# Expert stage of a hybrid decoder layer: full-width vector work, and TensorE's width choices moved together to the head of the loop body

**Profiler page.** The page is one execution under the profiler, slowest core; times in us unless marked ns, Lnnn a source line. Parts: engine busy times, 40 slices in busy tenths (PEclk is TensorE's granted clock), DMA queues, the critical chain, the costliest instruction groups (busy, mean ns, idle before and its releaser), DMA issues. The chain is left out here.

```text
span 4168.1 us, 56537 instructions
## 1 busy us (share of the span) xinstructions
PE 3476.2 (83%) x21889; PEld 2930.2 (70%) x21890; DVE 1480.8 (36%) x3882; ACT 692.1 (17%) x1505; POOL 335.3 (8%) x459
## 2 busy tenths in 40 slices
PE   7879999889898998989587886777699978688776
PEld 4457777557577584864387885777699978688776
DVE  3425676243533535325422221222123322222222
ACT  2213334121211222212110010000011101010000
POOL 0000000002020110211200000000010000100000
PEclk9975577887777887779698998888899989899888
DMA  2010000100000000015386773667589977677763
GB/s 96 9 43 1 1 1 1 28 16 1 16 1 12 4 1 16 1 55 187 102 261 200 248 231 110 199 197 231 149 270 304 298 230 234 205 244 241 230 186 92
DMA packets 389571, 515.93 MB, mean 124 GB/s; under 512 B 20520, under 2 KB 300744, under 8 KB 389064
## 3 DMA queue, kind: packets, MB, share of 16 engines
q1 hardware_dynamic: 369128, 441.24, 32.4%
q0 software_dynamic: 18496, 63.48, 6.3%
q10 hardware_dynamic: 1440, 4.74, 0.3%
HBM read 471.38 MB, written 38.04 MB: 122 GB/s over the span
## 5 line engine op out<-in xcount | busy, mean ns | idle before, releaser
L490 PE MATMUL x_PU<-x_hT,w 128*128 128x128 f32 (+5 forms) x8192 | 1057.8, 294 | 394.4 <-issue 390.8
L490 PEld LDWEIGHTS x_PU<-x_hT,w 128*128 128x128 f32 x8192 | 1042.2, 199 | 411.0 <-issue 401.3
L523 PE MATMUL x_PY<-x_act_T,x_w 128*128 128x128 f32 (+5 forms) x4096 | 518.9, 285 | 0.1
L523 PEld LDWEIGHTS x_PY<-x_act_T,x_w 128*128 128x128 f32 x4096 | 502.1, 191 | 3.3 <-DVE x_act_T L604 0.2
L566 ACT ACTIVATE x_sig<-x_glu 128x128 f32<-128x128 f32 (+5 forms) x256 | 82.2, 321 | 1743.8 <-DVE x_glu L594 1743.8
L594 DVE TENSOR_SCALAR x_glu<-x_PU,x_bias 128x128 f32<-128x128 f32 (+5 forms) x256 | 93.1, 364 | 727.5 <-PE x_PU L490 708.4
L611 DVE TENSOR_SCALAR x_yT<-x_PY,x_bias 128x128 f32<-128x128 f32 (+5 forms) x256 | 81.5, 360 | 427.8 <-PE x_PY L523 427.8
L667 POOL DMA_INDIRECT out_rows<-x_ysb,x_idx_out x54 | 86.4, 1600 | 1782.0 <-DVE x_ysb L624 1494.3
L1591 PE MATMUL f_PX<-xnT,f_W 128*128 128x512 f32 x384 | 176.9, 622 | 17.9 <-DMA f_W<-in_w_in 17.9
L1591 PEld LDWEIGHTS f_PX<-xnT,f_W 128*128 128x128 f32 x384 | 76.2, 200 | 120.0 <-issue 96.8
L860 PE MATMUL p_PP<-w_nsa,xnT 128*128 128x512 f32 (+1 forms) x384 | 141.7, 529 | 3.0 <-ACT gates L901 1.5
(11 more groups left out here) (874 smaller groups left out, 4863.4 us busy)
## 6 DMA issues: line engine op xcount, KB each, us to landing
w<-in_moe_w SPq DMA_DIRECT2D x256, 1024.0 KB, 7.7
x_w<-in_moe_w SPq DMA_DIRECT2D x64, 2048.0 KB, 8.9
f_W<-in_w_in SPq DMA_DIRECT2D x12, 512.0 KB
w_nsa<-in_w_in SPq DMA_DIRECT2D x8, 652.0 KB, 13.5
yT<-in_x SPq DMA_DIRECT2D x8, 512.0 KB, 6.5
c_W<-in_nsa_cmp_w SPq DMA_DIRECT2D x2, 2048.0 KB
wout<-in_w_out SPq DMA_DIRECT2D x8, 512.0 KB, 12.4
x<-in_x ACTq DMA_DIRECT2D x8, 512.0 KB
```

The lines of the kernel that those rows point to most:

```text
L490: last = nc.tensor.matmul(PU[:, c % 4, side, 0:N], w1[c // 2][:, k, side, (c % 2) * P:(c % 2 + 1) * P], hT[:, k, 0:N], start=(k == 0), sto ...
L523: last = nc.tensor.matmul(PY[:, pair % 2, c % 2, 0:N], w2[c // 4][:, k, (c % 4) * P:(c % 4 + 1) * P], act_T[:, k, 0:N], start=(k == 0), st ...
```

**Old kernel.**

| what | value |
|---|---|
| device time, median of 3 (range) | 4226.51 us (4139.47 to 4243.41) |
| span of the profiled execution | 4168.1 us |
| busy TensorE, VectorE, ScalarE, GpSimd | 83%, 36%, 17%, 8% |
| line 490 matmuls, x8192 | 1057.8 us busy, 394.4 us idle before them, 390.8 of it "issue" |
| line 523 matmuls, x4096 | 518.9 us busy, 0.1 us idle before them |
| granted TensorE clock, 2600 to 3100 us and 3100 to 3600 us | 0.88 and 0.94 |
| DMA, the same two stretches | 205 and 260 GB/s |

**Computes.**

```
# D_MODEL = D_FF = 1024, SEQ = 1024, N_EXPERTS = 32, TOP_K = 4
def expert(tok, g, e):                      # rows of the tokens that chose expert e
    u = h[tok] @ w1[e] + b1[e]              # 1024 -> 2048
    glu = minimum(u[:, :D_FF], 7.0)
    lin = clip(u[:, D_FF:], -7.0, 7.0)
    act = glu * sigmoid(1.702 * glu) * (lin + 1.0)
    y = act @ w2[e] + b2[e]                 # 1024 -> 1024
    return y * g[:, None]
out[tok] += expert(tok, g, e)               # for each of the 32 experts
```

**Patch.** VectorE and ScalarE lose the choice of width: they always work on 256 columns, and on both halves of the scaled rows. PSUM tiles that TensorE fills only in part are cleared once by VectorE ahead of the loop, instead of `yT`, and GpSimd waits for one more such clear. TensorE keeps its six widths. Its comparisons are inverted, so that in program order the five comparisons stand together, followed by the bodies for 256, 192, 160, 144, 136 and 128.

```diff
-                with eng.If(count < widths[0] + 1):
-                    body(widths[0])
+                with eng.If(count > widths[0]):
+                    least(widths[1:])
                     eng.nop()
                 with eng.Else():
-                    least(widths[1:])
+                    body(widths[0])
                     eng.nop()
             least(WIDTHS)
...
-                by_width(act, count, lambda N: sigmoids(n, N))
+                sigmoids(n)
...
-            nc.vector.memset(yT[:, :, :], 0.0).then_inc(q["init"], 1)
-            dve.wait_ge(q["init"], 2)
+            nc.vector.memset(PU[:, :, :, :].rearrange("p a b c -> p (a b c)"), 0.0).then_inc(q["init"], 1)
+            nc.vector.memset(PY[:, :, :, :].rearrange("p a b c -> p (a b c)"), 0.0).then_inc(q["init"], 1)
+            dve.wait_ge(q["init"], 3)
...
-                    nc.vector.tensor_scalar(glu[:, b, 0:N], PU[:, c % 4, 0, 0:N], bias[:, c:c + 1], LIMIT,
+                    nc.vector.tensor_scalar(glu[:, b, :], PU[:, c % 4, 0, :], bias[:, c:c + 1], LIMIT,
                                             ALU.add, ALU.min).then_inc(q["glu_ready"], 1)
...
-                    if N > P:
-                        dve.wait_ge(q["scat1"], 16 * dve.snap(seconds) + 16)
-                for g in range(2 if N > P else 1):
+                    dve.wait_ge(q["scat1"], 16 * dve.snap(seconds) + 16)
+                for g in range(2):
                     last = nc.vector.tensor_scalar(ysb[:, g, cols], PT[:, g, :], gate[:, g:g + 1], None, ALU.mult)
...
-                by_width(dve, count, lambda N: wide(n, N))
+                gated(n)
+                for pair in range(3):
+                    outputs(n, pair)
+                finish(n, 0)
+                outputs(n, 3)
+                finish(n, 1)
+                if first:
+                    with dve.If(count > P):
+                        dve.reg_add(seconds, seconds, 1)
+                    dve.nop()
```

More of the change, by code:

```diff
@@ L561, in copy_turned, with sigmoids @@
                 nc.scalar.activation(hT[:, :, P:GROUP], whole, ACT.Copy).then_inc(q["hT_ready"], 1)
-            def sigmoids(n, N):
+            def sigmoids(n):
                 for c in range(FC):
                     act.wait_ge(q["glu_ready"], 8 * n + c + 1)
-                    nc.scalar.activation(sig[:, c % 2, 0:N], glu[:, c % 2, 0:N], ACT.Sigmoid, scale=ALPHA).then_inc(q["sig_ready"], 1)
+                    nc.scalar.activation(sig[:, c % 2, :], glu[:, c % 2, :], ACT.Sigmoid, scale=ALPHA).then_inc(q["sig_ready"], 1)
             def group(n, e, j, count, ahead):
@@ L581, in _ @@
             dve.reg_mov(seconds, 0)
+            LINKS = 3 + 2 * FC
+            nc.vector.memset(PU[:, :, :, :].rearrange("p a b c -> p (a b c)"), 0.0).then_inc(q["init"], 1)
+            nc.vector.memset(PY[:, :, :, :].rearrange("p a b c -> p (a b c)"), 0.0).then_inc(q["init"], 1)
+            dve.wait_ge(q["init"], 3)
             dve.sem_inc(q["u_used"], 4)
@@ L584, in _, with gated @@
             dve.sem_inc(q["yT_ready"], 2)
-            LINKS = 3 + 2 * FC
-            nc.vector.memset(yT[:, :, :], 0.0).then_inc(q["init"], 1)
-            dve.wait_ge(q["init"], 2)
             dve.wait_ge(q["bias_in"], 16)
-            def gated(n, N):
+            def gated(n):
                 for c in range(FC):
@@ L593, in gated, with outputs @@
                     dve.wait_ge(q["u_done"], 8 * n + c + 1)
-                    nc.vector.tensor_scalar(glu[:, b, 0:N], PU[:, c % 4, 0, 0:N], bias[:, c:c + 1], LIMIT,
+                    nc.vector.tensor_scalar(glu[:, b, :], PU[:, c % 4, 0, :], bias[:, c:c + 1], LIMIT,
                                             ALU.add, ALU.min).then_inc(q["glu_ready"], 1)
-                    nc.vector.tensor_scalar(lin[:, b, 0:N], PU[:, c % 4, 1, 0:N], bias[:, FC + c:FC + c + 1], LIMIT,
+                    nc.vector.tensor_scalar(lin[:, b, :], PU[:, c % 4, 1, :], bias[:, FC + c:FC + c + 1], LIMIT,
                                             ALU.add, ALU.min).then_inc(q["u_used"], 1)
                     dve.wait_ge(q["u_used"], 8 * n + c + 5)
-                    nc.vector.tensor_scalar(lin[:, b, 0:N], lin[:, b, 0:N], -LIMIT, 1.0, ALU.max, ALU.add).then_inc(q["links"], 1)
+                    nc.vector.tensor_scalar(lin[:, b, :], lin[:, b, :], -LIMIT, 1.0, ALU.max, ALU.add).then_inc(q["links"], 1)
                     dve.wait_ge(q["links"], LINKS * n + 3 + 2 * c + 1)
-                    nc.vector.tensor_tensor(lin[:, b, 0:N], lin[:, b, 0:N], glu[:, b, 0:N], ALU.mult).then_inc(q["links"], 1)
+                    nc.vector.tensor_tensor(lin[:, b, :], lin[:, b, :], glu[:, b, :], ALU.mult).then_inc(q["links"], 1)
                     dve.wait_ge(q["links"], LINKS * n + 3 + 2 * c + 2)
                     dve.wait_ge(q["sig_ready"], 8 * n + c + 1)
-                    nc.vector.tensor_tensor(act_T[:, c, 0:N], lin[:, b, 0:N], sig[:, b, 0:N], ALU.mult).then_inc(q["act_ready"], 1)
-            def outputs(n, N, pair):
+                    nc.vector.tensor_tensor(act_T[:, c, :], lin[:, b, :], sig[:, b, :], ALU.mult).then_inc(q["act_ready"], 1)
+            def outputs(n, pair):
                 dve.wait_ge(q["y_done"], 4 * n + pair + 1)
@@ L610, in outputs, with finish @@
                     f = 2 * pair + c
-                    last = nc.vector.tensor_scalar(yT[:, f, 0:N], PY[:, pair % 2, c, 0:N], bias[:, 2 * FC + f:2 * FC + f + 1],
+                    last = nc.vector.tensor_scalar(yT[:, f, :], PY[:, pair % 2, c, :], bias[:, 2 * FC + f:2 * FC + f + 1],
                                                    None, ALU.add)
                 last.then_inc(q["yT_ready"], 1)
-            def finish(n, N, half):
+            def finish(n, half):
                 cols = slice(half * BANK, (half + 1) * BANK)
@@ L647, in group @@
                     ahead[0]()
-                by_width(dve, count, lambda N: wide(n, N))
+                gated(n)
[8 more added lines that the diff above has]
+                    dve.nop()
+                else:
+                    dve.reg_add(seconds, seconds, 1)
             groups(dve, group)
@@ L657, in _ @@
             nc.gpsimd.iota(idx_out[:, :], pattern=[[0, 2]], base=S, channel_multiplier=1).then_inc(q["pool_copy"], 1)
-            pool.wait_ge(q["init"], 2)
+            pool.wait_ge(q["init"], 3)
             pool.wait_ge(q["pool_copy"], 1)
```

**Effect.** New time over old: 1.021, so slower.

The changed kernel takes 4267.09 us (median of 4 runs, 4224.19 to 4270.74). The kernel before, run beside it, takes 4182.99 us. The ratio is 1.021, with a 95% interval of 1.0145 to 1.0274: the change made the kernel slower by some 61 to 115 us. Whether by more than 2% the interval leaves open. The forecast was 4200 us and slightly faster. The chip runs some executions in a slower state, and every ratio here leaves those out, so it need not be the quotient of the two medians.

A forecast was written before the change was run, and what follows sets the result against it. The prediction took TensorE to bound the expert stage, idle between experts on instruction fetch after far jumps. Its terms summed as -69 + 30 + 13 = -26 us, hence 4200 us, between 4120 and 4265 us 8 times in 10.

The forecast's parts named there:

- the seven starts on which the forecast had its saving: TensorE between experts: 128 to 160 and 128 to 144 twice each, 144 to 160, 136 to 192, 160 to 256: minus 69 us.
- with the comparisons together every body is one far jump away, and 256 none: TensorE's choice of width: grouped comparisons shorten the jumps to wide bodies, the ground for minus 69 us.
- the nine changes to 136 or 144 keep three jumps: TensorE between experts: these nine width changes keep their number of far jumps; no term in the sum.
- Five changes to 128 go from 13 to 18 us: TensorE, 128 body no longer at the head: five changes from another width cost more, within plus 30 us.
- The one change from 128 to 136: TensorE between experts: this start goes from 0.9 to 6 us, within the plus 30 us.
- Far jumps cost about 6 us each: TensorE's gaps between experts read as instruction fetch after far jumps, estimated from 12.70 us for two and 17.74 for three.
- The risk named, that a repeated 128 stops being free: Repeated 128 experts: 12 us per jump over five bodies, seven adding 84 us, time near 4285 us; slower by over 2%: 0.11.
- The wider vector work: Vector operations of 478 instead of 346 ns, mostly hidden under matmuls; the last turn back shows plus 8 us.
- The clears of PSUM: Clearing PSUM ahead of the two passes adds some 5 us.
- The other hope, that TensorE's gaps shrink when the other engines fetch less: Shorter gaps everywhere if VectorE and ScalarE fetches delay TensorE's: could give 4100 us; faster by over 2%: 0.14.
- its sum of -26 us: Whole kernel: -69 + 30 + 13 = -26 us, hence 4200 us.

The follow-up runs named there:

- TensorE's half of the change alone: Kernel before with only TensorE's comparisons inverted and bodies widest first, VectorE and ScalarE keeping six widths: 4280.99 us, ratio 1.0259.
- the vector half alone: Changed kernel with the earlier order of comparisons and bodies, VectorE and ScalarE always at 256 columns: 4200.58 us, ratio 1.0064 to the kernel before.

**Why the prediction was wrong.**

The main cause of the measured outcome: the change took a chain of far jumps (jumps over a whole body) off the way into the wide bodies and put it on the way out of them, and TensorE's idle time between experts grew from 394 to 454 us. TensorE's half of the change alone has the same 454 us, and it alone made the kernel slower (ratio 1.0259, 1.0187 to 1.0331). When each body was given one branch to the common end, with the comparisons and the bodies left in their order, the idle time fell to 313 us and the kernel took 4122.51 us, 1.2% less than before the change.

Added up over the 32 experts, the seven starts on which the forecast had its saving, all into wider bodies, fell by 32 us in all. The eight starts behind a body of 144 or more columns that lead to a narrower one rose by 72 us. The other seventeen rose by 22 us, of which the repeats of 128 have 18. The sum is 62 us (one wait of 2.07 us on VectorE, which went away, is not in it).

- The step that failed: "with the comparisons together every body is one far jump away, and 256 none". That is right for the way in, and the sum counted only the way in, as though every body still left in one jump. In the nested form the end of each choice stands behind the next narrower body, so 256 leaves in five jumps, 192 in four, 160 in three. Behind these three bodies the starts of the next expert went from 93.5 to 143.3 us in all: 256 to 144 from 17.42 to 40.41, 192 to 128 from 13.35 to 29.11, 160 to 128 from 13.27 to 24.03, and 160 to the last expert, which the forecast left out, from 10.37 to 25.13. With one branch per body to the common end these starts took 51.6 us.
- The same step hid in "the nine changes to 136 or 144 keep three jumps", which the sum put at nothing. They rose by 17 us in all: 256 to 144 by 23 us, the others together fell by 6 us.
- In and out together the number of far jumps of a visit is unchanged, so moving them need not have cost anything. Into and out of 256 took 56.5 us and now takes 65.0, into and out of 192 took 42.6 us and now takes 47.7. But the three starts from 128 over 160 and 256 to 144 took 71.3 us before and take 72.0 now, a balance. Why the balance is a loss elsewhere, as around the first repeats of 128 and before the last expert, no run shows.
- The saving on the way in was 69 us in the forecast, and 32 us came: 128 to 160 twice, 7.8 and 7.3 us, 144 to 160 5.5 us, 136 to 192 10.6 us, but 160 to 256 only 14.5 us instead of 27 (the three jumps out of 160 are in it), and 128 to 144 became 7 us dearer each time.
- "Five changes to 128 go from 13 to 18 us" was 25 us in the forecast and came as 33 us, for another reason. From 136, which has one jump out, they stayed at 12.8 and 12.7 us. From 144, 160 and 192, with two to four jumps out, they took 19.3, 24.0 and 29.1 us. The one change from 128 to 136 that was to go from 0.9 to 6 us took 6.58 us.
- Far jumps cost about 6 us each: as a rough size this held in 136 to 128 before (two jumps, 12.70 us) and 256 to 144 after (seven jumps, 40.41 us, 5.8 each). It is no fixed price. After the change the starts from 136 to 136, three jumps each, took 14.97, 8.35 and 18.18 us. Branches that stand together cost little. With five comparisons in a row a repeated 128 starts after 0.53 us.
- The risk named, that a repeated 128 stops being free, came in a small form. Three of seven repeats took about 7 us, the four that came later in one row of repeats about 0.5 us: plus 18 us, not 84. With one branch per body to the common end two of these three were free again, with the body in the same place, so the place alone does not decide it.
- The wider vector work was sized rightly: 8 us more wait at the last turn back, and 12 us in the expert stage with that half alone. The clears of PSUM, forecast at 5 us, take 2.7 us of VectorE ahead of each of the two passes. The other hope, that TensorE's gaps shrink when the other engines fetch less, is refuted: with the vector half alone the gaps stayed at 390 us.
- The forecast started from 4226.51 us, and beside the changed kernel the kernel before took 4182.99 us. From there its sum of -26 us gives 4157 us, so the sum was off by 110 us, more than the 67 us between 4200 and 4267.09 show.

What is left open: the stages ahead of the experts, which the change does not touch, ended 17 to 42 us later in the five profiles of altered kernels than in the one of the kernel before. The granted TensorE clock in the first 2000 us was 0.76 to 0.77 in them and 0.78 in that one. The fastest kernel here, with one branch per body to the common end and the 128 body first, has the 17 us. The kernel before has only one profile, with a span of 4168.1 us beside medians of 4182.99 and 4189.13 us, and this does not tell drift from effect, so the comparisons above go by the expert stage. There the idle time repeats well: two kernels with the nested exits have 454.2 and 454.4 us, and two with TensorE's program of before have 394.3 and 390.4 us.

**What to carry to other kernels.**

Count the far jumps of a whole turn of a loop: out of the present body, back to the head and into the next one. Look at where the ends of nested choices land in the compiled order, since a tidy group of comparisons can leave its ends scattered. Where bodies are long, give every body one way in and one way out. Weigh each transition by how often it comes: here the repeats of the commonest body lost 18 us, nearly as much as the one start behind the 256 body (23 us).

**What the runs showed of the hardware.**

- Where the compiled order has far jumps, TensorE stood idle for roughly 5 to 6 us per jump, and the profile calls this time issue: 12.70 us for two (136 to 128 before), 17.74 us for three (136 to 136 before), 40.41 us for seven (256 to 144 in the changed kernel). Some jumps cost less: with one branch per body to the common end, 256 to 144 has three and took 9.49 us. The instruction queue moved 283, 296 and 241 packets of 16.4 KB with idle times of 394, 454 and 313 us. I read the gaps as fetches of code. The Trainium skill, on the page "Runtime: NRT & Kernel Launch", section "Instruction fetch mechanics", says that instructions are refilled in blocks of 16 KiB and that a taken branch to a target outside the present window waits for a fetch. The packet size and the gaps agree with that.
- Recently used code seems to be kept. In the changed kernel repeated 128 experts start after 0.53 us, though every turn has about 816 matmul and weight-load instructions (two for each of the 408 matmul records of a turn), a jump over five bodies and a jump back. The same section of the Trainium skill gives TensorE an instruction memory of 128 KiB, or 2048 instructions, and calls it a queue that is refilled in order; a note in it speaks of two lines of 16 KiB, 256 instructions each, and of no cache. By these figures the turn is over three blocks (an estimate), so the 0.53 us does not fit two lines and refilling in order; it would fit code kept in the 128 KiB.
- Where a body begins seems to matter too. In the changed kernel 128 to 144 took 12.90 to 13.21 us, then three matmuls, then another 2.1 to 2.2 us, while 128 to 136 took 6.6 to 6.8 us with the same number of jumps. With one branch per body to the common end and the bodies narrowest first, which moves the 144 body, 128 to 144 took 7.50 and 7.99 us without a second stop, and there both starts from 128 to 160 stopped again behind 11 matmuls. A block boundary just behind the start of a body would do this; where the boundaries lie no trace shows.
- A gap has a second price. The 128 body's up matmuls take 28.85 us after a gap of 0.5 us and 30.5 us or more after one of 7 us. The granted clock in these stretches of the changed kernel was 1.00 and 0.93 to 0.94.
